# The split weights' tile moved by 64 bytes within its partition

## The diff under test

Two small tiles of 64 bytes per partition are set up, one ahead of `weights_parts` and one behind it. Nothing reads or writes them. `weights_parts` begins 64 bytes further, at 64 bytes past a multiple of 128, and all left tiles behind it begin 128 bytes further, at their old place within 128 bytes. The right side stays where it was, and no instruction is added or taken away.

```diff
         self.open_block = None
         self.sb("right_tiles_at_64_bytes", [P, 8], side="right")
         self.raw = self.sb("weights_raw", [P, 2, WK * P])
+        self.sb("lines_ahead_of_parts", [P, 16])
         self.parts = self.sb("weights_parts", [P, 2, 2, WK * P], F32R)
+        self.sb("lines_behind_parts", [P, 16])
         self.psum = ctx.enter_context(nc.psum_tensor("psum", [P, 8, HALF], F32))
         self.scratch_stored = self.sem("scratch_stored")
```

## The program it belongs to

```python
h = rms_norm(x, norm_mix_pre)
proj = h @ w_in
...
for i in range(N_BRANCHES):
    gate = jax.nn.sigmoid(h @ w_gate[i] + b_gate[i])
    merged = merged + gate * (branches[i] @ w_branch_up[i])
x = x + rms_norm(merged @ w_out, norm_mix_post)
h2 = rms_norm(x, norm_mlp_pre)
u = jax.nn.relu(h2 @ w_mlp_in)
x = x + rms_norm((u * u) @ w_mlp_out, norm_mlp_post)
...
proj = jnp.einsum('btd,de->bte', h, lp['w_in'])
...
return jnp.einsum('bte,ed->btd', cat, lp['w_out']), h_final
```

## The kernel as it stood

| what | value |
|---|---|
| time, median of three runs | 2668.94 us |
| span of the profiled execution | 2667.0 us |
| TensorE matrix multiplies, busy | 2588.1 us, 97% of the span |
| TensorE weight loads, busy (beside the multiplies) | 2048.9 us, 77% |
| VectorE busy | 1649.1 us, 62% |
| ScalarE busy | 1142.8 us, 43% |
| GpSimd busy | 162.1 us, 6% |
| mean granted TensorE clock | 0.995 of full speed |

### One profiled run, no edit

One profiled execution on the slowest core, in us unless ns is written; L12 is line 12 of the kernel. 1 busy time (PEld: TensorE's weight loads), 2 busy tenths in 40 slices (PEclk: granted clock), 3 DMA queues, 4 the chain that ended last, 5 costly groups with the idle time before them and its releaser, 6 DMA issues.

```text
span 2667.0 us, 34884 instructions
## 1 busy us (share of the span) xinstructions
PE 2588.1 (97%) x14276; PEld 2048.9 (77%) x14276; DVE 1649.1 (62%) x2139; ACT 1142.8 (43%) x1688; POOL 162.1 (6%) x290
## 2 busy tenths in 40 slices
PE   7999999999999999999999999999999999999999
PEld 6878777666877866778888878888876788888777
DVE  4374553444344355874987767756667799963854
ACT  5462222343433445553455455344478722234131
POOL 0111210000100000100121100000000000000000
PEclk9999999999999999999999999999999999999999
DMA  4413321200323211661343478863211111113341
GB/s 167 141 59 67 58 44 58 66 33 32 115 67 110 65 37 55 211 244 48 119 168 137 162 252 302 272 224 127 82 40 52 55 64 57 58 52 115 110 172 50
DMA packets 104574, 289.74 MB, mean 109 GB/s; under 512 B 11240, under 2 KB 16136, under 8 KB 104416
## 3 DMA queue, kind: packets, MB, share of 16 engines
q1 hardware_dynamic: 81120, 208.01, 23.1%
q0 software_dynamic: 23296, 79.51, 9.2%
HBM read 225.54 MB, written 61.93 MB: 108 GB/s over the span
## 4 chain that ended last, share of the span: by engine, by line
PE 42%; DVE 5%; ACT 2%; DMA 1%; issue 1%; DVEq 0%; SPq 0%; ACTq 0%
PE psum L319 17%; PE psum L3580 16%; PE psum L3876 3%; PE psum L5255 2%; PE psum L368 1%; DMA weights_raw_second<-in_w_mlp_back 1%; PE psum L384 0%; DVE pool_arena L4982 0%; PE psum L3934 0%; DVE lru_convolved L4454 0%; PE psum L4537 0%; PE psum L4331 0%; DMA weights_raw<-in_gain_rows 0%; ACT lru_gated_input L4374 0%; DVE weights_parts L286 0%
## 5 line engine op out<-in xcount | busy, mean ns | idle before, releaser
L319 PE MATMUL psum<-mixer_in,weights_parts 128*128 128x512 f32 x2016 | 468.1, 393 | 2.2 <-DVE weights_parts L286 2.2
L319 PEld LDWEIGHTS psum<-mixer_in,weights_parts 128*128 128x128 f32 x2016 | 377.1, 188 | 93.8 <-issue 9.7
L514 PE MATMUL psum<-hidden,weights_parts 128*128 128x512 f32 x1536 | 405.0, 411 | 6.1 <-ACT early_gate L537 5.3
L514 PEld LDWEIGHTS psum<-hidden,weights_parts 128*128 128x128 f32 x1536 | 284.8, 192 | 82.0 <-issue 15.3
L3580 PE MATMUL psum<-mixer_in,weights_parts 128*128 128x512 f32 x1104 | 255.5, 391 | 0.0
L286 DVE TENSOR_TENSOR weights_parts<-weights_raw,weights_parts 128x1024 fp32r<-128x1024 f32 (+2 forms) x110 | 107.4, 977 | 237.2 <-ACT weights_parts L268 237.1
L319 PE MATMUL psum<-hidden,weights_parts 128*128 128x512 f32 x1104 | 253.5, 391 | 0.0
L3580 PE MATMUL psum<-mlp_in,weights_parts 128*128 128x512 f32 x1080 | 250.9, 392 | 1.3 <-DVE weights_parts L3430 1.2
L3580 PEld LDWEIGHTS psum<-mixer_in,weights_parts 128*128 128x128 f32 x1104 | 207.3, 188 | 45.4
L319 PEld LDWEIGHTS psum<-hidden,weights_parts 128*128 128x128 f32 x1104 | 207.3, 188 | 45.5 <-issue 0.2
L3580 PEld LDWEIGHTS psum<-mlp_in,weights_parts 128*128 128x128 f32 x1080 | 202.5, 188 | 47.0 <-DVE weights_parts L3430 2.9
(11 more groups left out here) (569 smaller groups left out, 4065.0 us busy)
## 6 DMA issues: line engine op xcount, KB each, us to landing
weights_raw<-in_w_in SPq DMA_DIRECT2D x69, 512.0 KB, 3.6
hidden_sums_scratch<-y POOLq DMA_DIRECT2D x84, 256.0 KB, 2.7
weights_raw<-in_w_gate SPq DMA_DIRECT2D x32, 512.0 KB, 3.7
gate_scratch<-early_gate SPq DMA_DIRECT2D x64, 256.0 KB, 2.2
gate<-gate_scratch POOLq DMA_DIRECT2D x32, 512.0 KB, 4.4
weights_raw<-in_w_mlp_back SPq DMA_DIRECT2D x30, 512.0 KB, 5.4
weights_raw_second<-in_w_mlp_back SPq DMA_DIRECT2D x30, 512.0 KB, 4.4
mod_weights<-in_mod_w POOLq DMA_DIRECT2D x48, 256.0 KB, 3.9
```

What stands on the lines that cost most here:

```text
L319: mm = nc.tensor.matmul(c.psum[:, bank + h, 0:cols], c.parts[:, s, wp, at], moving(k, xp, h), start=(n < halves), stop=(n >= halves * (3 * ...
L514: mm = nc.tensor.matmul(c.psum[:, bank, :], c.parts[:, s, wp, at], self.hidden[:, k, xp, h * HALF:(h + 1) * HALF], start=(k == 0 and n == ...
```

## Forecast, written ahead of the run

TensorE, busy 97% of the span, was taken as the bound; 15.2 us from stationary and 1.7 us from moving split weights, counted as 15 of 17 us, gave 2654 us, range 2646 to 2670.

## Timing with the edit

About level: a run takes 0.36% more time than it did.

The changed kernel takes 2678.96 us (median of five runs, 2676.76 to 2680.46), against 2668.14 us before in the same comparison: 10.8 us more, a ratio of 1.0036 with a 95% interval of 1.0023 to 1.0048. It is slower, where 15 us less had been forecast.

The account below looks back on a forecast made before the run.

Parts of the forecast that it names:

- TensorE bounds the kernel, and only the cost of a product can change: Whole kernel: TensorE is busy 97% of the span with almost no idle time before products, so one product's cost matters.
- Products of the trace before show a price of the tile's place, 1.9 ns with split weights stationary, 6 ns with them moving: Trace before: about 1.9 ns extra for 128 loaded columns, 6 ns for 512 streamed; the 64 bytes should remove it.
- Only the split weights' tile moves: Memory layout: only one tile's place changes, stationary for nearly every product and moving for 288; no added instruction, wait or traffic.
- The sum of 15 us: Products with split weights: 8,000 x 1.9 ns = 15.2 us plus 1.7 us; 15 of 17 us counted, as some stretches wait.
- The moving split weights would give 1.7 us: The 288 products streaming the split weights as moving operand: 6 ns saved on each, 1.7 us in all.
- ScalarE's and VectorE's writes keep their cost: Writes into the split weights' tile: cost unchanged by the move, ScalarE's at 849 ns on average.
- The other side: Shifted tile meets moving tiles in the same half of 128 bytes: 1.5 ns on 8,000 products, 2681 us; slower had 0.07.

## Review

### Why the prediction was wrong

The main cause of the loss: all left tiles behind the split weights moved by 128 bytes, and the pace of TensorE depends on how far the moving operand lies from the stationary one modulo 256 bytes, not modulo 128. In the changed kernel the activations on the left side (`hidden`, `mlp_in`, `branches`, `glu_parts` and the left part of `mixed_parts`) came to lie 128 bytes off the split weights modulo 256, and `mlp_in` 128 bytes off `mixer_in`, where it had been at none. With that 128-byte shift of the left tiles alone, the split weights left where they were, the kernel took 2686.13 us, 17.8 us more than the 2668.31 us measured beside it. With the 64 bytes of the split weights alone, every other tile kept at its place modulo 256, it took 2656.85 us, 11.5 us less. The change did both and took 2678.96 us; filling in 128 bytes more behind the split weights, which puts the left tiles back to their place modulo 256, took 22.1 us off it. The effects of the two single shifts do not add up to the 10.8 us of the change, because the distance between two tiles depends on both shifts.

Point by point:

- **TensorE bounds the kernel, and only the cost of a product can change.** Right. Its busy time grew by 11.0 us, from 2588.1 to 2599.1, and the time by 10.8 us.
- **Products of the trace before show a price of the tile's place, 1.9 ns with split weights stationary, 6 ns with them moving.** The differences were real, but they were read as the price of one tile's own place. They are prices of a distance between two tiles, (moving - stationary) modulo 256: 64 bytes (activations at 192, split weights at 128) and 192 bytes (split weights at 128, `mixer_in` at 192). With all large operands at 0 modulo 256 instead of at 192, the pace was 226.7 ns in both kernels, and the times were 2654.60 and 2656.85 us, with overlapping intervals of the ratio; and in the changed kernel `branches` past `mlp_in`, both at 64, kept its 227.0 ns. So at 0, 64 and 192 the own place costs nothing.
- **Only the split weights' tile moves.** This is the step that failed. The prediction treated the left tiles, which moved by 128 bytes and kept their place within 128, as not moved at all: it gave their products past split weights the gain of all others, and put `mlp_in` past `mixer_in` at no change. `mlp_in` past `mixer_in`, a product without split weights, went from 227.9 to 233.3 ns in the changed kernel, and the groups of `hidden` (the 1,104 of the unit products) and of `mlp_in` (the 1,080 of the MLP) past split weights from 253.5 to 257.7 and from 250.9 to 255.2 us.
- **The sum of 15 us.** For products whose distance did become zero it held: `mixer_in` past split weights went from 229.0 to 226.9 ns, as forecast, which gave 4.1 + 2.2 us in its two largest groups. But these are only some 3,200 of the 8,000 products to which the prediction gave the gain. For the others, some 4,900 products and nearly all of left tiles, the sign was wrong: 2.6, 4.2 and 4.3 us more in the three largest groups. Summed over the groups of all lines, the busy time of `mixer_in` past split weights fell by 6.4 us, that of the other activations past split weights rose by 13.7 us and that of `mlp_in` past `mixer_in` by 1.5 us. When the left tiles were put back to their place modulo 256, nearly the forecast gain came: 14.8 us of TensorE busy time and 11.5 us of time less than before. The term was thus a little too large: at line 514 the 1,536 products of `hidden`, interleaved with other work, gave only 2.3 us, 1.5 ns each.
- **The moving split weights would give 1.7 us.** Their distance from `mlp_in` became 128 (192 and 64), and 12 of them past `mlp_in` took 2.79 us (from 1172.36 to 1175.15 us of the trace), 232.5 ns each, against 233.3 before: no gain worth the name. Past `mixer_in`, at no distance, 12 took 2.75 us, 229.2 ns each, against 233.3 before.
- **ScalarE's and VectorE's writes keep their cost.** Right: 848 ns against 849, and VectorE's busy time 1649.9 against 1649.1 us.
- **The other side.** It was named as the shifted tile meeting the moving ones in the same half of 128 bytes, at 2681 us, with a chance of 0.07 for a loss. That is 2 us from the measured time, by luck: in the changed kernel `mixer_in` and `mlp_in` both lie in that half with the split weights, and the first is the fastest case (226.9 ns) and the second a dear one (233.1 ns). The rival charged 1.5 ns on all 8,000 products, where some gained 2.1 ns and others lost about 4.

The paces of all six kernels, in stretches of the MLP stage with no idle time before them and a granted clock of 1.00 (start-to-start time of 48 products of `mixer_in` and 36 of `mlp_in`, both past split weights):

| kernel | place of split weights, left, right, modulo 256 | `mixer_in`: distance, ns | `mlp_in`: distance, ns | time, us |
|---|---|---|---|---|
| before | 128, 192, 192 | 64, 229.0 | 64, 228.9 | 2668.14 |
| changed | 192, 64, 192 | 0, 226.9 | 128, 233.1 | 2678.96 |
| split weights alone | 192, 192, 192 | 0, 226.7 | 0, 226.7 | 2656.85 |
| left tiles alone | 128, 64, 192 | 64, 229.0 | 192, 233.1 | 2686.13 |
| all at 0 | 0, 0, 0 | 0, 226.7 | 0, 226.7 | 2654.60 |
| split weights opposite | 64, 192, 192 | 128, 232.3 | 128, 232.5 | 2692.53 |

What stays open is what collides. Each product has a weight load beside it (in the kernel before the multiplies keep TensorE busy for 97% of the span and the loads for 77%, so they overlap), so reads of the next stationary operand and of the moving one run together, and the distance of their addresses would matter there; this is only argued, and no run took the loads away. The mean duration of a load, 188 ns in the groups of `mixer_in` and `mlp_in` past split weights, is the same before and after, so it does not show it.

The Trainium skill, "TensorE: Matmul & The Clock Gate", section "Step-by-step: what each phase is for", says that TensorE has two independent read ports and that "Loading the next tile's weights doesn't steal SBUF read bandwidth from the running matmul." No run here separates the two reads, so none refutes the sentence. But the measurements give a limit to what may be concluded from it for the pace: with the loads and the products unchanged, the place of their operands alone moved a product between 226.7 and 233.1 ns.

### What to carry to other kernels

Where every product has a weight load of its own, compare the start-to-start time of stretches with different pairs of tiles, and put the moving and the stationary operand at the same place modulo 256 bytes (shown here for float32r products of 128 x 128 by 128 x 512 alone). A filler tile moves everything allocated behind it: work out the new places of all of them, to a modulus larger than the one you believe in. A group whose operands the change was not meant to touch, and whose pace moves all the same, is the quickest way to find what moved.

### What the runs showed of the hardware

- The pace of a 128 x 128 by 128 x 512 float32r product with its own load depends on the distance of its operands modulo 256 bytes: 226.7 ns at 0, 229.0 ns at 64, 232.3 to 233.1 ns at 128 and 233.1 ns at 192, in stretches of 36 and 48 with the split weights stationary. Distances between these were not tried. It is not symmetric: a moving operand 64 bytes above the stationary one costs 2.3 ns, one 64 bytes below it (192 modulo 256) 6.4 ns.
- A distance of 256 is as good as none. With all at 0 modulo 256, `mixer_in` lies at no distance from the split weights modulo 512 and `mlp_in` at 256, and both take 226.7 ns in the same kernel. With all at 192 modulo 256, `hidden` and `mlp_in` lie 256 bytes off the split weights modulo 512, and in the changed kernel `mixer_in` does; they take 226.7 and 226.9 ns. `branches` and `mlp_in` lay at no distance modulo 512 in the kernel before, and took 227.0 ns.
- A multiple of 64 or 128 bytes is no virtue in itself: all operands at 0 and all at 192 gave the same pace, 226.7 ns. Fillers of less than 256 bytes alone span 2654.60 to 2692.53 us, 1.4%, with the same instructions.
